# The first weights of a hybrid decoder layer: four quarter transfers against one, with paced dummy products

**Trace summary.** How to read it: one execution, slowest core, us unless ns; L and a number is a source line. 1 busy time by engine, 2 the same in 40 slices (tenths; PEclk the granted TensorE clock), 3 DMA queues, 4 the chain that set the end, 5 groups by cost and what they waited for, 6 DMA issues and landing times.

```text
span 236.3 us, 4398 instructions; the slowest of 8 cores (235.1 to 236.3 us)
## 1 busy us (share of the span) xinstructions
PE 225.3 (95%) x1818; PEld 218.9 (93%) x1818; DVE 88.3 (37%) x303; ACT 56.0 (24%) x136; POOL 30.8 (13%) x74
## 2 busy tenths in 40 slices
PE   6978999999999999999999999999999999999990
PEld 5748999999799999999999999999999999999980
DVE  1423359716020343112556464655546451000013
ACT  3232006510101000223533242423324251000010
POOL 0000800980000000441000000000000022111110
PEclk9999999999999999999999999999999999999996
DMA  6999999999999999999999988987878870000002
GB/s 147 231 332 317 318 297 245 337 346 338 313 333 305 334 350 340 338 344 340 338 333 355 322 323 291 286 301 257 308 250 294 277 275 0 3 0 3 0 0 96
DMA packets 10531, 60.34 MB, mean 255 GB/s; under 512 B 1488, under 2 KB 2016, under 8 KB 3728
## 3 DMA queue, kind: packets, MB, share of 16 engines
q1 hardware_dynamic: 9936, 58.84, 76.1%
q0 software_dynamic: 288, 0.84, 1.0%
q10 hardware_dynamic: 288, 0.39, 0.5%
HBM read 58.66 MB, written 1.40 MB: 254 GB/s over the span
## 4 chain that ended last, share of the span: by engine, by line
PE 85%; DMA 5%; DVE 3%; ACT 3%; SPq 2%; issue 0%; DVEq 0%
PE PS L326 64%; PE PS L479 17%; DMA ring<-weights 5%; ACT prob L517 2%; SPq L268 1%; PE PS L375 1%; PE PS L429 1%; PE PS L402 1%; SPq L267 1%; ACT L523 1%; DVE big L644 0%; DVE prob L637 0%; PE PS L414 0%; DVE yg L765 0%; DVEq L126 0%
## 5 line engine op out<-in xcount | busy, mean ns | idle before, releaser
L326 PE MATMUL PS<-h2g,ring 128*128 128x138 f32 x704 | 83.4, 280 | 0.0
L326 PEld LDWEIGHTS PS<-h2g,ring 128*128 128x128 f32 x704 | 83.2, 189 | 0.0
L479 PE MATMUL PS<-act,ring 128*128 128x136 f32 x352 | 40.9, 279 | 0.0
L479 PEld LDWEIGHTS PS<-act,ring 128*128 128x128 f32 x352 | 40.8, 190 | 0.0
L540 ACT ACTIVATE conv<-ext,vec 128x138 f32<-128x138 f32 x44 | 19.7, 494 | 52.1 <-DVE ext L722 52.1
L326 PEld LDWEIGHTS PS<-hn,ring 128*128 128x128 f32 x256 | 30.6, 189 | 1.3 <-issue 0.8
L326 PE MATMUL PS<-hn,ring 128*128 128x138 f32 x256 | 31.5, 281 | 0.2 <-ACT gates L523 0.2
L734 DVE SCALAR_TENSOR_TENSOR conv<-ext,vec,conv 128x138 f32<-128x138 f32 x88 | 27.7, 357 | 0.8
L721 DVE TENSOR_TENSOR ext<-PS,inv 128x138 f32<-128x138 f32 x22 | 6.6, 301 | 32.0 <-PE PS L326 32.0
L326 PEld LDWEIGHTS PS<-xg,ring 128*128 128x128 f32 x128 | 16.2, 189 | 2.6 <-DMA ring<-weights 1.8
L326 PE MATMUL PS<-xg,ring 128*128 128x138 f32 (+1 forms) x128 | 17.0, 289 | 1.5 <-DMA ring<-weights 1.4
(11 more groups left out here) (136 smaller groups left out, 172.3 us busy)
## 6 DMA issues: line engine op xcount, KB each, us to landing
ring<-weights SPq DMA_DIRECT2D x53, 1024.0 KB, 16.8
xT<-x SPq DMA_DIRECT2D x4, 266.0 KB, 6.1
ring<-weights SPq DMA_DIRECT2D x4, 256.0 KB, 7.5
u<-uext POOLq DMA_DIRECT2D x1, 336.0 KB, 8.6
table<-tables SPq DMA_DIRECT2D x1, 297.0 KB, 13.0
y<-yg SPq DMA_DIRECT2D x1, 276.0 KB, 2.4
y<-yg ACTq DMA_DIRECT2D x1, 276.0 KB, 2.2
wgrp<-pool_w SPq DMA_DIRECT2D x1, 256.0 KB, 16.9
```

Source lines behind the costliest of these rows:

```text
L326: ins = pe.matmul(out, w, row(n), start=n == 0, stop=n == count - 1)
L479: ins = pe.matmul(acc(f"down{m}")[:, 0:TOKENS], w, act[:, k, :], start=k == 0, stop=k == NFF - 1)
```

**Timings so far.**

- time, median of 2 runs: 241.67 us (240.48 to 242.87)
- the profiled execution's own time: 238.09 us
- its span, slowest core (core 7): 236.3 us
- spans of the 8 cores: 235.1 to 236.3 us
- TensorE busy: 225.3 us (95%), 1818 matmul instructions
- TensorE's waits, whole span: 2.2 us for weights at line 342 (2 times), 1.4 us for weights at line 326 (once), 1.1 us for ones, 0.6 us for ScalarE at line 487, 0.2 us for ScalarE at line 326
- chain that ended last: TensorE 85%, DMA 5%, VectorE 3%, ScalarE 3%, SyncE's queue 2%
- granted TensorE clock, mean of each core: 0.989 to 0.997

**Reference program.**

```python
def layer(x, ...):
    h = rmsnorm(x, g_mix)
    z = h @ w_in
    u, q, k, v, gl = jnp.split(z, SPLITS, axis=-1)
    a = pool_mix(u, pool_prefix, pos0, w_pool_grp, pool_scale)
    o, k_state, v_state = attend(q, k, v, sinks)
    ga, gb = jnp.split(jax.nn.sigmoid(gl), N_BRANCHES, axis=-1)
    mixed = ga * (a @ w_branch_pool) + gb * (o @ w_branch_attn)
    x = x + mixed @ w_out
    f, conv_state = conv_ffn(x, conv_prefix, g_ffn, w_up, conv_w, conv_b, w_down)
    return x + f, ...
```

**Patch.** The four parts of activations become three (2, 3 and 3 groups). The first pair of weights becomes one transfer of whole 8 KB rows, issued behind the first part; the other two parts follow it. TensorE waits for the whole pair ahead of the first k product. The 8 dummy products, which ran back to back, become 16: eight steps of two, and each step from the second on waits for GpSimd to have cleared `hn` (8x138 elements in each partition) once more. The dummies now write another PSUM bank.

```diff
@@ -77,7 +77,9 @@
 AUX = 3
 SCORES = 4
 
-WARM = 8
+PACES, PACED = 8, 2
+
+X_PARTS = [slice(0, 2), slice(2, 5), slice(5, KD)]
 
 Y_PARTS = [slice(0, KD // 2), slice(KD // 2, KD)]
 
@@ -192,8 +194,8 @@
             return ctx.enter_context(nc.semaphore(name))
 
 
-        x_in = [sem(f"x_in{n}") for n in range(4)]
-        w_first = [sem(f"w_first{n}") for n in range(4)]
+        x_in = [sem(f"x_in{n}") for n in range(len(X_PARTS))]
+        w_first = sem("w_first")
         w_in = [sem(f"w_in{n}") for n in range(RING)]
         vec_in, ident_in, table_in = sem("vec_in"), sem("ident_in"), sem("table_in")
         cache_in, pool_in, conv_in = sem("cache_in"), sem("pool_in"), sem("conv_in")
@@ -225,6 +227,7 @@
                                                         sem("d_done"))
         sq_summed, prefix_done, tails_done = sem("sq_summed"), sem("prefix_done"), sem("tails_done")
         pool_step = sem("pool_step")
+        paced = sem("paced")
 
         block = ctx.enter_context(nc.Block())
 
@@ -263,9 +266,10 @@
         def _(sp):
 
             first = weights[0].rearrange("p (t c) -> p t c", c=P)
-            for n in range(4):
-                sp.dma_start(xT[:, 2 * n:2 * n + 2, :], x[:, 2 * n:2 * n + 2, :]).then_inc(x_in[n], 16)
-                sp.dma_start(ring[:, 0, 4 * n:4 * n + 4, :], first[:, 4 * n:4 * n + 4, :]).then_inc(w_first[n], 16)
+            for n, part in enumerate(X_PARTS):
+                sp.dma_start(xT[:, part, :], x[:, part, :]).then_inc(x_in[n], 16)
+                if n == 0:
+                    sp.dma_start(ring[:, 0, :, :], first).then_inc(w_first, 16)
             for i in range(1, PAIRS):
                 if i >= RING:
 
@@ -295,8 +299,8 @@
 
                 pair, n = divmod(tile_no, 16)
                 if pair == 0:
-                    if n % 4 == 0:
-                        pe.wait_ge(w_first[n // 4], 16)
+                    if n == 0:
+                        pe.wait_ge(w_first, 16)
                 elif n == 0:
                     pe.wait_ge(w_in[pair % RING], landed(2 * pair))
                 return ring[:, pair % RING, n, :]
@@ -332,8 +336,11 @@
 
 
             pe.wait_ge(ones_done, 1)
-            for n in range(WARM):
-                pe.matmul(PS[:, SCORES, 0:P], ones[:, :], ones[:, :], start=True, stop=True)
+            for n in range(PACES):
+                if n:
+                    pe.wait_ge(paced, n)
+                for _ in range(PACED):
+                    pe.matmul(PS[:, AUX, 0:P], ones[:, :], ones[:, :], start=True, stop=True)
 
             keys, values = start_acc("k")[:, 0:COLS], start_acc("v")[:, 0:COLS]
             for n in range(KD):
@@ -491,7 +498,9 @@
             a.dma_start(vec[:, :], vectors).then_inc(vec_in, 16)
             for n in range(4):
                 rows = slice(2 * n, 2 * n + 2)
-                a.wait_ge(x_in[n], 16)
+                for i, part in enumerate(X_PARTS):
+                    if part.start <= rows.stop - 1 < part.stop:
+                        a.wait_ge(x_in[i], 16)
                 a.activation(sqx[:, rows, :], xT[:, rows, :], ACT.Square).then_inc(x_sq, 1)
 
             def rough_inverse_root(n, cols):
@@ -583,8 +592,9 @@
             dve.memset(eps[:, :], EPS).then_inc(ones_done, 1)
             dve.wait_ge(vec_in, 16)
             for k in range(KD):
-                if k % 2 == 0:
-                    dve.wait_ge(x_in[k // 2], 16)
+                for i, part in enumerate(X_PARTS):
+                    if k == part.start:
+                        dve.wait_ge(x_in[i], 16)
                 dve.tensor_scalar(xg[:, k, :], xT[:, k, :], vec[:, V_GMIX + k:V_GMIX + k + 1], None, ALU.mult)\
                     .then_inc(xg_done, 1)
                 if k >= 3 and k % 2:
@@ -771,6 +781,9 @@
             chain = Chain(pool, pool_step)
             link = chain.link
             link(pool.memset(qx[:, :], 0.0))
+            for n in range(PACES - 1):
+                pool.memset(hn[:, :, :], 0.0).then_inc(paced, 1)
+                pool.wait_ge(paced, n + 1)
 
 
             wait_read(pool, "v")
```

**Forecast.** The prediction took TensorE to bound the kernel, busy for 95% of the span. Starting the first q product near 17.0 instead of 18.46 us was to gain about 1.4 us, giving 240.4 us, range 238.5 to 242.3.

**Effect.** The edit saved 0.74% of the run time.

The changed kernel is faster: the ratio of its times to those of the kernel before is 0.9926, with a 95% interval of 0.9902 to 0.9949. On the median of 240.39 us of the kernel before (24 executions beside it) that is 240.39 × 0.0074 = 1.8 us. The median of the changed kernel is 237.88 us.

The account below looks back on a forecast made before the run.

Parts of the forecast that it names:

- TensorE bounds the kernel and the start of the first q product carries over to the end: Whole kernel: TensorE busy 95% of the span, later waits only 0.8 us, so an earlier q start shortens it nearly one for one.
- When the first pair lands and the dummies end: Loading at the start: whole first pair of weights landed at 8 to 9.5 us, last dummies ending near 9.3 us.
- the last activations land 2 us earlier, near 12 us instead of 13.8: Loading: two megabytes at a rate between 194 and 348 GB/s land about 2 us earlier, last activations near 12 us.
- 16 products take 7.1 us without a pause and end near 16.8 us: k and v products: 16 × 0.45 = 7.1 us if the dummies keep TensorE fast, from 9.5 to about 16.8 us.
- the gain is the wait for the second pair, 1.42 us on core 7: Before the first q product: start at 18.46 us includes a 1.42 us weight wait; gain 18.46 − 17.0, about 1.4 us.
- the dummies keep TensorE fast: Before the k and v products: dummies lasting to near 9.3 us keep row starts 0.45 us apart, not 0.89.
- The feared way to the other side: Dummies: 1.6 us memsets run them until 12.7 us, or half-idle ones leave TensorE slow; 243.0 us; slower by over 2%: 0.03.

**Why the prediction was right in size, and where its account failed.**

The forecast was a small gain, 241.67 to 240.4 us or 1.3 us, with full rows landing sooner and the dummies keeping TensorE fast. Measured was a ratio of 0.9926 (0.9902 to 0.9949), 1.8 us, or 2.3 us with the five longest executions of the kernel before counted in. The agreement in size is luck: the forecast gain was a wait on one core of one trace, and the measured one comes from other cores. The median of 237.88 us lies below the stated 238.5 to 242.3 us, because the base, 241.67 us from two executions, was itself 1.3 us above the 240.39 us of the longer series; 241.67 × 0.9926 would be 239.9 us.

**The main cause.** The time is that of the slowest of eight cores, and the change made the cores alike. In the kernel before, the slowest core took 237.8 us in the mean of 18 executions and the mean core 235.9; after, 235.7 and 235.2. Two things add up. With the transfers alone (old dummies) the mean core stayed at 235.9 us, but the slowest came down to 236.7: 1.1 us, or 0.8 us against the 237.5 us of the kernel before in the same series. The time of that kernel, 0.9982 of the time before (0.9950 to 1.0014), is not clear of no gain. The paced dummies on top took the slowest core to 235.7: another 1.0 us, and 0.8 us on the mean core, between different series of executions. With quarters of 2 KB rows put back into the changed kernel, the cores lay at 234.2 to 237.7 us again and the kernel took 239.59 us in one execution. What the paced dummies are worth with the old transfers stays open: no time of that kernel can be held against the others.

In the traces each half mends what the other leaves. With the transfers alone no core waited for weights behind its first q product, but that product came at 18.53 us in the mean. With the dummies alone it came at 16.3 to 17.5 us on the four cores that can be compared, and three of them then waited 0.8 to 1.1 us for weights near 26 us. With both it came at 17.55 us, and no wait for weights followed.

**That TensorE bounds the kernel and the start of the first q product carries over to the end: held, but for later waits for weights.** From that product to the end of the span on the slowest cores it is 236.3 − 18.46 = 217.8 us before and 235.7 − 18.36 = 217.3 us after. The prediction took the waits behind that product, 0.8 us, from one core. Core 5 of the same trace began its first q product at 17.41 us, 1.05 us sooner, and ended only 0.2 us sooner, at 236.1 us: it waited 1.05 us for weights at 26.9 us.

**When the first pair lands and the dummies end: held.** 8 to 9.5 us was forecast for the pair; it landed at 8.4 to 8.8 us on the eight cores (issued near 1.19 us, 7.2 to 7.6 us to landing). The memsets took 7.54 / 7 = 1.08 us each and the dummies ended at 9.3 us, as forecast.

**That the last activations land 2 us earlier, near 12 us instead of 13.8: failed.** They landed at 12.6 to 13.4 us, against 12.3 to 14.2 before, 0.2 us earlier in the mean. The queues did move more, 262 instead of 194 GB/s from 8 to 12 us on the two slowest cores. But the 194 GB/s from which the 2 us were worked out was the lowest of the eight cores: six moved 215 to 376 GB/s in that stretch, and over 4 to 12 us the mean core moved 228 GB/s before and 252 after. And a megabyte of weights now lies ahead of three quarters of the activations, where before only its quarters lay between them.

**That 16 products take 7.1 us without a pause and end near 16.8 us: failed by the wait left out of the sum.** Four products need only the first part of activations; for the fifth, every core waited, 0.3 to 1.8 us, until 11.4 to 12.9 us. The first q product therefore came at 16.9 to 18.4 us instead of 17.0.

**That the gain is the wait for the second pair, 1.42 us on core 7: failed.** That core starts its q product at 18.46 us before, and the slowest core of the changed kernel at 18.36. By the two profiled executions alone the change is worth 0.15 us (238.09 to 237.94). The gain lies in cores that the one trace of before didn't have: in a second trace, of 240.96 us, the slowest core waited 2.00 us for the last quarter of the first pair, 1.29 us for the second pair and 1.35 us for the fourth, and began its q products at 20.11 us.

**That the dummies keep TensorE fast: held, and worth more than the prediction gave it.** It named slow products as a risk of the new dummies; in the kernel before they were already there on seven of eight cores of its trace. With the transfers alone, TensorE idle from 4.8 to 8.7 us or longer, the first products started 0.89 us apart on all cores. Five of them show a granted clock of 0.50 in that stretch, the lower of its two levels (1.2 of 2.4 GHz); the other three show 1.00 there, though their products lay as far apart, so here the spacing is the surer sign. That put the first q product at 18.53 us in the mean, against 17.55 with the paced dummies. The Trainium skill says in "TensorE: Matmul & The Clock Gate", Part 1, that the slow level is the default and activity releases it; the traces agree, since with the transfers alone every start, after 3.9 us or more of idle, was slow, and in the changed kernel, where the first product followed the paced dummies without a gap, none was.

**The feared way to the other side**, memsets of 1.6 us or half-idle dummies that leave TensorE slow, didn't occur: TensorE idled 0.4 to 1.4 us in all between the dummies, and the products ran 0.45 us apart.

**What to carry to other kernels.**

When every core runs the same program and the slowest sets the time, read all cores and more than one execution before pricing a change: a wait on the slowest core of one trace may be worth little, and the scatter much. Load what gates the first work in one transfer of long rows, and let TensorE's filler work last until that load has landed, since an idle gap there costs the wait and can cost a slow stretch behind it. Count, for each part that moves back in the queue, the wait that it makes.

**What the runs showed of the hardware.**

- Busy queues moved little more than half as much at first with the weights in 2 KB rows and eight interleaved transfers: from 4 to 8 us, 113 to 168 GB/s on six of eight cores at 85 to 97% busy, against 218 to 250 GB/s with the weights in 8 KB rows at 87 to 99%. Whether the rows or the number of transfers does it is open. The Trainium skill, "DMA: Bandwidth & Descriptors", Specifications, puts the least transfer for line rate at 512 B; by that rule 2 KB rows should not have been slow, and here the measurement decides.
- That penalty is uneven, and part of it is only a delay: two of the eight cores, the same program on the same weights, moved 237 and 242 GB/s in that stretch and 197 and 194 in the next, from 8 to 12 us, where the other six moved 215 to 376.
- The fall to the slow rate need not come with the idle stretch. In the second trace of the kernel before, core 2 idled for 2.64 us, ran its first products at the fast rate, and fell while busy: the granted clock is 0.84 from 7.4 to 8.6 us and 0.50 from 8.6 to 11.6 us. The length of the gap alone doesn't decide it either: in the first trace of the kernel before, core 3 went on at the fast rate after 2.58 us of idle and core 7 at the slow rate after 1.48 us.
